# Shift rows issued one group sooner, a chunk scaling moved up, and a halo mask added by VectorE instead of multiplied in by TensorE

## The diff under test

The row of `sh0` is made behind group 11 and not 12, that of `sh1` behind group 13 and not 14, and that of `sh2` behind group 16 (`kv`), ahead of the values and not behind their first part. ScalarE scales its chunk of `hT` ahead of the copy of the last first partial sum. The mask of the halo was a sum with the identity times a row of 0 or -1e30, two products ahead of the scores of block 0; now the scores start the sum, and VectorE adds the number to the 128 columns of the block before.

```diff
-SHIFT_AT = {12: 4, 14: 5}
+SHIFT_AT = {11: 4, 13: 5, 16: 6}
...
-    neg0 = own("neg0", [256], BF16)
+    negp = own("negp", [1], F32)
...
                 mod_row(j, SC0 + j + 1, bank(6))
                 if j == 1:
                     first_part(6)
+                scale(j)
+                if j == 1:
                     first_part(7)
-                scale(j)
...
-            e.memset(neg0, 0.0)
...
-            ts(neg0[:, 0:128], hp[:, 0:1].broadcast_to([128, 128]), -1.0, -NEG, ALU.add, ALU.mult).then_inc(dve_su, 1)
+            ts(negp, hp, -1.0, -NEG, ALU.add, ALU.mult).then_inc(dve_su, 1)
...
             def select_max(i):
                 ghp, n = unit(i)
                 e.wait_ge(pe_S, i + 1)
+                if n == 0:
+                    ts(SC[:, :, 0:128], SC[:, :, 0:128], negp, None, ALU.add, ALU.bypass).then_inc(dve_ng, 1)
+                    e.wait_ge(dve_ng, ghp + 1)
                 e.copy_predicated(out=SC[:, :, 0:128], mask=mcur_b, data=SC[:, :, 128:256]).then_inc(dve_cp, 1)
...
-                if n == 0:
-                    for b in range(2):
-                        mm(SC[:, 2 * b:2 * b + 2], ident, neg0.unsqueeze(1).broadcast_to([128, 2, 256]), True, False)
                 for c in range(2):
                     for r in range(2):
                         rows = slice(64 * r, 64 * r + 64)
                         m = mm(SC[:, 2 * r + c, :], qT[rows, c0 + c, sl(n)], kdup[rows, g, n * 128:n * 128 + 256],
-                               n > 0, n > 0 or c == 1)
+                               True, True)
                 m.then_inc(pe_S, 1)
...
             vblock(8, bank(2 * p, 128, 256)).then_inc(pe_g, 1)
-            row("sh2", cact, 6, 2, False, False)
             begin(V1)
```

More of the change, by code:

```diff
@@ L232, in build_nc @@
     pe_S, pe_T, pe_PV, pe_mix, pe_sel, pe_o = sem("pe_scores"), sem("pe_ptrans"), sem("pe_pv"), sem("pe_mix"), sem("pe_gatesel"), sem("pe_out")
-    act_gr, act_h = sem("act_gaterow"), sem("act_h")
+    act_gr, act_h, dve_ng = sem("act_gaterow"), sem("act_h"), sem("dve_halomask")
     act_su, act_sq, act_ev, act_mr, act_t = sem("act_setup"), sem("act_sq"), sem("act_hT"), sem("act_modrow"), sem("act_tanh")
```

## The program it belongs to

```python
# BATCH 4, SEQ 2048, D_MODEL 2048, 16 query heads, 2 KV heads, head 64, window 128
mod = silu(c) @ w_ada + b_ada
shift, scale, gate = jnp.split(mod, 3, axis=-1)
h = rms_norm(x, norm_g) * (1.0 + scale[:, None, :]) + shift[:, None, :]
z = h @ w_in
q, k, v, g_attn, u, v_s, g_sgu = jnp.split(z, splits, axis=-1)
attn = sliding_window_sink_attention(q, k, v, sinks) * silu(g_attn)
#   scores of each block of 128 queries against the block before and its own;
#   block 0 of a sequence has no block before: those scores are -inf
sgu = chunked_spatial_gating(u, v_s, ln_g, ln_b, w_s, b_s) * silu(g_sgu)
y = concatenate([attn, sgu]) @ w_out
return rms_norm(x + gate[:, None, :] * y, final_g)
```

## Where the time went without the edit

| | |
|---|---|
| time, median of 3 runs | 568.93 us (568.69 to 569.0) |
| the profiled execution: its own time | 567.05 us |
| its span, slowest core (core 2) | 565.5 us |
| spans of the eight cores | 557.6 to 565.5 us |
| PE / DVE / ACT / POOL busy | 499.5 / 277.5 / 190.0 / 135.7 us |
| the chain that ended last | PE 71%, DMA 9%, DVE 7%, issue 4%, ACT 4%, POOL 2% |

### Its profile

One profiled execution on the slowest core, in us unless ns is written; L12 is line 12 of the kernel. 1 busy time (PEld: TensorE's weight loads), 2 busy tenths in 40 slices (PEclk: granted clock), 3 DMA queues, 4 the chain that ended last, 5 costly groups with the idle time before them and its releaser, 6 DMA issues.

```text
span 565.5 us, 9105 instructions; the slowest of 8 cores (557.6 to 565.5 us)
## 1 busy us (share of the span) xinstructions
PE 499.5 (88%) x2954; PEld 235.1 (42%) x2954; DVE 277.5 (49%) x521; ACT 190.0 (34%) x539; POOL 135.7 (24%) x154
## 2 busy tenths in 40 slices
PE   0336799789999997799999999999999999999992
PEld 0333444334444474344444444444444444444440
DVE  2343315544000027354644756576678847765553
ACT  1565450010000024165652334254654354122221
POOL 6121700000000023002000220300002625576671
PEclk9995799979999999999999999999999999999997
DMA  8999999999999969999999677499942950653314
GB/s 234 239 259 235 162 152 160 152 162 153 160 154 136 136 93 175 172 154 160 154 165 131 83 112 105 57 155 162 159 67 85 184 180 2 233 213 150 149 75 149
DMA packets 61761, 85.06 MB, mean 150 GB/s; under 512 B 1466, under 2 KB 57874, under 8 KB 58388
## 3 DMA queue, kind: packets, MB, share of 16 engines
q0 software_dynamic: 55920, 55.58, 71.9%
q1 hardware_dynamic: 4612, 28.33, 14.2%
q10 hardware_dynamic: 1184, 0.57, 0.5%
HBM read 131.66 MB, written 8.39 MB: 248 GB/s over the span
## 4 chain that ended last, share of the span: by engine, by line
PE 71%; DMA 9%; DVE 7%; issue 4%; ACT 4%; POOL 2%; another core or an unknown queue 1%; DVEq 0%; ACTq 0%; POOLq 0%; SPq 0%
PE pp L878 69%; DMA aT<-x 4%; DMA ring<-w_in 4%; ACT sb_P L576 1%; DMA hTa<-ln_g 1%; PE pp L999 1%; DVE tnha L627 1%; ACT vn L495 1%; DVE aT L624 1%; DVE pp L751 1%; DVE sb_nmax L759 1%; DVE sb_lnst L824 1%; ACT tnha L597 1%; DVE mrow L627 0%
## 5 line engine op out<-in xcount | busy, mean ns | idle before, releaser
L878 PE MATMUL pp<-hTa,ring 128*128 128x512 bf16 x768 | 175.0, 383 | 8.8 <-DMA ring<-w_in 5.3
L878 PEld LDWEIGHTS pp<-hTa,ring 128*128 128x128 bf16 x768 | 73.7, 99 | 103.1 <-issue 23.8
L878 PE MATMUL pp<-ring,aT 128*128 128x512 bf16 x512 | 113.3, 379 | 1.8 <-DVE mrow L627 1.3
L878 PEld LDWEIGHTS pp<-ring,aT 128*128 128x128 bf16 x512 | 49.1, 98 | 60.6 <-issue 4.2
L567 ACT ACTIVATE sb_P<-sb_P,sb_rden 128x128 bf16<-128x128 bf16 x128 | 40.9, 390 | 91.6 <-DVE sb_rden L766 91.6
L878 PE MATMUL pp<-ring,hTa 128*128 128x512 bf16 x256 | 57.6, 379 | 0.0
L576 ACT ACTIVATE sb_P<-pp,sb_nmax 128x129 bf16<-128x129 f32 x128 | 45.5, 370 | 29.9 <-DVE sb_nmax L759 29.9
L473 POOL TENSOR_TENSOR hTa<-hTa 128x512 f32<-128x512 f32 x31 | 50.9, 1661 | 13.3 <-DMA hTa<-x 9.5
L612 ACT ACTIVATE cacta<-hTa 128x512 bf16<-128x512 f32 x32 | 20.2, 631 | 65.5 <-POOL hTa L473 63.1
L878 PEld LDWEIGHTS pp<-ring,hTa 128*128 128x128 bf16 x256 | 24.2, 98 | 31.6 <-issue 4.5
L357 POOL DMA_DIRECT2D ring<-w_ada x9 | 11.9, 1327 | 88.6 <-PE pp L878 88.2
(11 more groups left out here) (137 smaller groups left out, 536.0 us busy)
## 6 DMA issues: line engine op xcount, KB each, us to landing
ring<-w_ada POOLq DMA_DIRECT2D x9, 2048.0 KB, 42.2
ring<-w_in POOLq DMA_DIRECT2D x5, 2048.0 KB, 52.7
aT<-x SPq DMA_DIRECT2D x9, 1024.0 KB, 10.7
ring<-w_out POOLq DMA_DIRECT2D x4, 2048.0 KB, 23.6
hTa<-x SPq DMA_DIRECT2D x8, 1024.0 KB, 5.3
y<-hTa SPq DMA_DIRECT2D x7, 1024.0 KB, 4.1
ring<-w_in POOLq DMA_DIRECT2D x12, 512.0 KB, 46.1
vn<-w_ada POOLq DMA_DIRECT2D x3, 2048.0 KB, 52.9
```

What stands on the lines that cost most here:

```text
L878: return e.matmul(out, lhsT=lhs, rhs=rhs, start=start, stop=stop)
```

## Forecast, written ahead of the run

Where the change acts, TensorE was taken to bound the kernel, except where it waits for weights. The terms 4.5 + 2.1 - 0.4, about 6.2 us faster, gave 562.8 us, range 560.5 to 566.5.

## On the chip

The kernel now needs 0.84% less time.

The changed kernel took 565.15 us (median of 10 runs), the kernel before 569.92 us beside it: ratio 0.9916, 95% interval 0.9894 to 0.9939, so 4.8 us faster (3.5 to 6.0). The profiled execution after took 567.05 us by its own time, its slowest core (core 2) 565.5 us, as before. That the two spans are equal says little: the other seven cores after lie between 557.0 and 561.6 us, and before seven of eight lie above 562 us.

What follows compares the result with a forecast made beforehand.

Steps and rivals of the forecast that it cites:

- the load of the first attention gate group's weights: At the first attention gate group: quarters issued about 4.6 us sooner, removing some 4.5 of 5.3 us of TensorE waits.
- The reason given for moving all three rows: Ahead of the values: two earlier shift rows keep issues from slipping; a tile 8 us too late would give 571 us.
- the mask: In the four first units: two products fewer each, 0.53 us per unit, 2.1 us in all on dense TensorE.
- the next scores come over 5 us later: VectorE's four additions, about 0.65 us each, have time before the next scores, so at most 0.5 us is given back.
- The chunk scaling: At 84.11 us: removes a 1.05 us wait, swallowed by TensorE's 4.83 us wait for a weight tile at 114.80; worth nothing.

## Afterwards

### Why the prediction was right, and where its sum was wrong

The kernel was forecast at 562.8 us, 6.1 us faster than the 568.93 us known then, and took 565.15 us, 4.8 us faster than the kernel before beside it (ratio 0.9916, 0.9894 to 0.9939).

**The cause is the load of the first attention gate group's weights, issued about 5 us sooner.** It is issued in four quarters, into the buffer of the third shift tile, and that tile's row of products frees the buffer. With the row ahead of the values' blocks and not among them, the load was issued at 202.75 us instead of 207.85 us on core 2, and TensorE's wait for it fell from 3.9 to 0.65 us in the mean of eight cores. The DMA engines had room: on core 2 they moved nothing from 206 to 210 us before, and 126 to 160 GB/s there after. With that row alone moved the kernel took 562.62 us beside 569.27 us before (ratio 0.9889); with only the other two shift rows moved it took 569.3 us beside 569.92 (ratio 0.9993) and waited as before. The prediction sized this term at 4.5 us, from 5.3 us of waits on the slowest core; all three rows alone gave 5.0 us (3.3 to 6.7). The mechanism held.

That the size came out so well is in part luck. The forecast had the last quarter land 4.6 us sooner on core 2, at 225.7 us; it landed at 229.05 us, and that core's wait fell only from 5.3 to 3.7 us. On the other seven it fell from 3.7 to 0.2 us in the mean. In the mean of all eight that is 3.3 us, less than 4.5. What makes up for it is a term that the sum did not have: the time from the first product of that group to the first scores fell by 5.1 us, and with the waits and 0.4 us of mask products taken off, 1.4 us stay. Most of them are products that ran slower behind a wait. Core 3 shows it: before, TensorE stood 3.26 us for a quarter, the granted clock then was 0.50 from 227 to 229 us (the lower of its two levels, 1.2 GHz), and 26 products took 7.46 us; on core 2 the clock stayed at 1.00 and 26 products took 5.77 us. Without the wait core 3 stays at 1.00 too.

The reason given for moving all three rows, that the two earlier ones keep the third tile from being late, was not needed: asked for at its old time, the tile was there for its row, 28 us later, in every core.

**The term that was wrong is the mask.** Four of the 32 attention units (0, 4, 8 and 12) need it. The prediction took 2.1 us for four pairs of products that leave a dense TensorE, and gave back at most 0.5 us for VectorE's additions. The exchange alone measured 569.23 us beside 569.27 us before (ratio 0.9995, 0.9982 to 1.0007), so nothing where 1.7 us were in the sum. Two readings failed. The price of a pair is 0.43 us, the change of the gap between neighbouring scores, not the 0.53 us between two starts. And "the next scores come over 5 us later" asked for the wrong waiter: with the addition TensorE waits behind units 4 and 12 (0.18 and 1.01 us) for ScalarE's copy of a gate row, which stands behind the unit's exponentials in ScalarE's order, and those stand behind VectorE's work. In unit 12 VectorE comes to the scores only after the statistics and the normalization of the last group, 2.8 us after they are there, so a pair of products less saves nothing, and the 0.73 us addition with its wait delays the copy: TensorE stood 1.01 us for the copy, and the two gaps around the unit grew from 18.39 to 19.20 us. With the mask left out altogether they were 18.34 us, and the kernel was 2.7 us faster than before (1.8 to 3.6), so the products had a price, and the addition is what gives it back; only 1.4 to 1.8 us of these 2.7 are found in the traces. The Trainium skill's page "VectorE: DVE Perf Modes" (Why PSUM operands drop a tier) says that an fp32 operand in PSUM leaves VectorE at its plain rate; the trace agrees: the same kind of instruction took 1.34 us for 1,024 fp32 elements per partition out of PSUM and 1.36 us for 2,048 out of SBUF, and the addition 0.73 us for 512 in PSUM.

**The chunk scaling was rightly worth nothing.** Moved alone it took TensorE's wait of 1.05 us away, and the kernel took 569.45 us beside 569.27 (ratio 1.0003, 0.9990 to 1.0017). The wait for the weight tiles behind it took the gain up: 4.6 and 4.8 us in the mean of eight cores in the two kernels with the scaling moved, 2.5 to 3.8 us in the six without, and the row made from the next tile began no sooner (114.2 and 114.4 us, against 113.6 to 114.0).

**What the changed kernel still waits for.** The worst core kept 3.7 us of the wait. Its last quarter landed 26.3 us after the issue (229.05 - 202.75), where before it was 22.5 us (230.34 - 207.85): issued 5.1 us sooner, it came 1.3 us sooner. Core 6 waited 3.0 us for the fourth shift tile. The Trainium skill's page "DMA: Bandwidth & Descriptors" (Issuing engines are not separate DMA queues) says that loads of all issuing engines run on the same 16 DMA engines and interleave; in this trace the next tiles are asked for by GpSimd from 212.5 us on and the gate's bias rows by SyncE at 218.6 us, but no run here took one of them away, so what held that quarter back is not shown.

### What to carry to other kernels

When a load waits for a buffer, look for the last reader of that buffer and see whether independent work stands ahead of it in its engine's order; moving a reader of 1 us past 4.6 us of other products was worth some 5 us here. Price a wait on the busiest engine with what the engine does behind it: most of 1.4 of the 5.1 us here was products that ran at a lower granted clock after a wait. Before work goes from the busiest engine to an idle-looking one, follow the receiving engine's order at each place where it would stand: the same 0.73 us was free in one unit, took back the gain in a second and cost more than it in a third. A short wait that stands ahead of a longer one for a transfer issued long before was worth nothing by itself.

### What was not expected of the hardware

The same load, issued at the same place of the same program, made one core wait over 5 us and another not at all. With the chunk scaling alone moved, cores 0, 2, 3, 4 and 7 issued it at 207.2 to 209.7 us and waited 4.9 to 5.8 us; cores 1, 5 and 6, which had come there somewhat sooner (204.3 to 205.8 us), did not wait. That they came sooner does not explain it: in the kernel before, core 6 issued the load at 205.2 us and waited 4.9 us. Why the load took less time in these three is not settled. The time of the kernel is that of the slowest core, so it follows the bad cases, and one profiled execution can show the worst core nearly unchanged (565.5 us before and after) while the median of the runs falls by 0.8%.
